# ScalarE reads all of the first tile's rows; VectorE's routing work and the first held weight loads change places

**Profile.** The page is one execution under the profiler, slowest core; times in us unless marked ns, Lnnn a source line. Parts: engine busy times, 40 slices in busy tenths (PEclk is TensorE's granted clock), DMA queues, the critical chain, the costliest instruction groups (busy, mean ns, idle before and its releaser), DMA issues.

```text
span 498.4 us, 8188 instructions
## 1 busy us (share of the span) xinstructions
PE 476.2 (96%) x3166; PEld 325.7 (65%) x3166; DVE 290.4 (58%) x550; ACT 194.5 (39%) x402; POOL 143.5 (29%) x206
## 2 busy tenths in 40 slices
PE   8999999999999999999999999999689999999993
PEld 4888788787788788768888888888232222223240
DVE  4889877889987877866474851466532321111201
ACT  6644134695777777763234321100012122111120
POOL 1208626559094000000000000000265544553121
PEclk9999999999999999999999999998899999999998
DMA  8570361220222022014457882956699999999932
GB/s 308 80 225 31 76 210 56 84 72 16 83 84 86 2 64 64 7 57 126 120 151 285 276 331 68 395 211 237 244 402 389 366 372 376 373 387 379 330 69 55
DMA packets 62057, 94.06 MB, mean 189 GB/s; under 512 B 13274, under 2 KB 45114, under 8 KB 62018
## 3 DMA queue, kind: packets, MB, share of 16 engines
q1 hardware_dynamic: 53840, 69.31, 40.4%
q10 hardware_dynamic: 4242, 15.75, 7.9%
q0 software_dynamic: 3936, 8.47, 6.8%
HBM read 86.10 MB, written 10.49 MB: 194 GB/s over the span
## 4 chain that ended last, share of the span: by engine, by line
PE 74%; DVE 13%; SPq 4%; ACT 4%; issue 2%; DMA 1%; POOL 0%; POOLq 0%; DVEq 0%; ACTq 0%
PE pj L2277 15%; PE pj L1866 10%; PE pj L1868 10%; PE pj L1867 10%; PE m_both L2314 8%; SPq L590 2%; PE tp L2219 2%; PE pj L2290 1%; DVE split L490 1%; PE m_both L1866 1%; PE m_both L1867 1%; PE sc_both L1867 1%; PE sc_both L1866 1%; PE m_both L1868 1%; PE sc_both L1868 1%
## 5 line engine op out<-in xcount | busy, mean ns | idle before, releaser
L1866 PE MATMUL pj<-h_high,split 128*128 128x512 f32 x192 | 76.7, 400 | 0.0
L1868 PE MATMUL pj<-h_high,split 128*128 128x512 f32 x192 | 74.9, 390 | 0.0
L1867 PE MATMUL pj<-h_low,split 128*128 128x512 f32 x192 | 74.8, 390 | 0.0
L687 POOL TENSOR_TENSOR rstd<-ssq,half_col 128x1 f32<-128x1 f32 x8 | 4.4, 553 | 196.0 <-DVE ssq L1167 183.1
L2277 PE MATMUL pj<-arena_front 128*32 128x512 f32 x408 | 56.2, 610 | 4.5 <-DVE arena_front L1775 4.3
L2277 PE MATMUL pj<-arena_back,arena_front 128*32 128x512 f32 x296 | 50.6, 594 | 1.8 <-ACT arena_front L1051 1.8
L1765 DVE SCALAR_TENSOR_TENSOR arena_back<-pj,rate_all,arena_back 128x256 f32<-128x256 f32 x11 | 5.3, 484 | 79.6 <-ACT arena_back L1079 79.6
L753 POOL DMA_INDIRECT arena_front<-h_rows,idx_quarters x40 | 40.3, 1008 | 19.3 <-issue 11.6
L490 DVE TENSOR_TENSOR split<-arena_front,split 128x2048 fp32r<-128x2048 f32 (+1 forms) x20 | 42.7, 2137 | 5.0 <-ACT split L471 5.0
L1866 PEld LDWEIGHTS pj<-h_high,split 128*128 128x128 f32 x192 | 36.1, 188 | 9.6 <-issue 2.3
L471 ACT ACTIVATE split<-arena_front 128x2048 fp32r<-128x2048 f32 (+1 forms) x20 | 34.8, 1742 | 18.3 <-PE sc_both L1868 10.9
(11 more groups left out here) (337 smaller groups left out, 1020.8 us busy)
## 6 DMA issues: line engine op xcount, KB each, us to landing
arena_front<-in_w_expert_up_dram SPq DMA_DIRECT2D x18, 1024.0 KB, 23.4
arena_back<-in_w_expert_up_dram SPq DMA_DIRECT2D x14, 1024.0 KB, 22.6
arena_front<-in_w_in_dram SPq DMA_DIRECT2D x12, 1024.0 KB, 5.4
arena_back<-in_w_expert_down_dram ACTq DMA_DIRECT2D x11, 1024.0 KB, 12.1
arena_back<-in_w_expert_down_dram SPq DMA_DIRECT2D x5, 1024.0 KB, 8.0
arena_front<-in_w_out_dram SPq DMA_DIRECT2D x4, 1024.0 KB, 6.0
arena_back<-in_x_dram SPq DMA_DIRECT2D x4, 512.0 KB, 6.1
arena_front<-in_w_ssm_glu_gate_dram SPq DMA_DIRECT2D x8, 256.0 KB, 2.7
```

Source lines behind the costliest of these rows:

```text
L1866: pe.matmul(dst, sh, mh, start=first and i == 0, stop=False)
L1867: pe.matmul(dst, sh, ml, start=False, stop=False)
L1868: ins = pe.matmul(dst, sl, mh, start=False, stop=last and i == len(terms) - 1)
```

**Starting point.**

| what | before |
|---|---|
| median of 3 runs | 499.25 us (498.96 to 500.09) |
| the profiled execution, its own time | 500.29 us |
| its span | 498.4 us |
| mean granted TensorE clock | 0.989 |
| PE busy | 476.2 us (96%) |
| DVE busy | 290.4 us (58%) |
| ACT busy | 194.5 us (39%) |
| POOL busy | 143.5 us (29%) |
| DMA | 94.06 MB, mean 189 GB/s |
| chain that ended last, by engine | PE 74%, DVE 13%, SPq 4%, ACT 4%, issue 2% |

**Task.**

```python
x = x + merged @ w_out[i]
h2 = rmsnorm(x, norm_ffn[i])
# hierarchical_moe(h2): t = h2, one row for each token
coarse = softmax(t @ w_coarse);  g_prob, g_idx = top_k(coarse, 1)
fine = (t @ w_fine).reshape(n_tok, N_GROUPS, EXPERTS_PER_GROUP)[arange(n_tok), g_idx]
top_vals, top_idx = top_k(fine, TOP_K)
top_w = softmax(top_vals) * g_prob            # gates of the two experts
gu = einsum('nd,edf->nef', t, w_up);  g_part, u_part = split(gu, 2)
act = silu(g_part) * u_part * gates[..., None]
x = x + einsum('nef,efd->nd', act, w_down)
```

**Change tried.** ScalarE applies both halves of the first tile's rows, and VectorE none. The rows' first half is collected in `mb[0]` instead of `tp[0]`. SyncE no longer waits for the stores of `h2_rows` before halves 5 to 7; the condition for halves 8 to 12 (the gather of tile 1 has landed) stays. On VectorE the gain of the last unit (which the store of `h2_rows` waits for) moves behind the ranking of the last tile, the picking of tokens for tile 2 moves behind the selections, and the reading of the token indices (which tile 1's gather waits for) moves behind the shares. On TensorE half a tile of `first_rows` takes the place of a filler (`spin`), and the order of `first_rows`, `count_places` and `place_tokens` changes.

```diff
--- before.py
+++ after.py
@@ -517,6 +517,7 @@
 
 
         idx_bank, share_bank, place_bank = sc[1][:, 2 * P:2 * P + 2 * NE], mb[0][:, 0:2 * 4 * NE], mb[1]
+        first_bank = [mb[0], tp[1]]
         over_bank = place_bank[0:1, TT * NE:TT * NE + 1]
 
         def load_down(eng, n):
@@ -632,8 +633,6 @@
             for n in range(ND):
                 load_down(sp, n)
             piece_used(sp, P_OUT + 2)
-            for t in range(TT):
-                sp.wait_ge(h2_stored[t], 16)
             for i in range(5, 8):
                 load_half(i)
             sp.wait_ge(gathered[1], 16)
@@ -1094,10 +1093,11 @@
             act.wait_ge(r_dve, 1)
             act.activation(below, below, ACT.Exp).then_inc(r_act, 1)
             act.wait_ge(small_loaded, 16 * 16)
-            act.wait_ge(xt_full, 1)
-            for k in range(DC // 2):
-                ins = act.activation(xgT[0][:, k, :], tp[0][:, k * P:(k + 1) * P], ACT.Copy, scale=gain_col[:, k:k + 1])
-            ins.then_inc(xt_done[0], 1)
+            for h in range(2):
+                act.wait_ge(xt_full, h + 1)
+                for k in range(DC // 2 * h, DC // 2 * (h + 1)):
+                    ins = act.activation(xgT[0][:, k, :], first_bank[h][:, (k % 4) * P:(k % 4 + 1) * P], ACT.Copy, scale=gain_col[:, k:k + 1])
+                ins.then_inc(xt_done[h], 1)
             for e in range(NT):
                 step(e)
             last_silu(0)
@@ -1697,17 +1697,18 @@
             choose(*BATCHES[1])
             turned2_piece(last, 0)
             row_piece(last, 1)
-            gained(1, TT - 1)
+            v.wait_ge(places_full, 2)
+            first_places(*BATCHES[1])
             turned2_piece(last, 1)
-            variance2(TT - 1)
             read_places(*BATCHES[1], 2)
-            pick_places(*BATCHES[1]).then_inc(pick_done, 1)
-            first_places(*BATCHES[1])
             choose(*BATCHES[2])
             select_first(*BATCHES[1])
+            variance2(TT - 1)
+            gained(1, TT - 1)
             v.wait_ge(places_full, 3)
             first_places(*BATCHES[2])
             select_first(*BATCHES[2])
+            pick_places(*BATCHES[1]).then_inc(pick_done, 1)
             read_places(*BATCHES[2], 3)
             pick_places(*BATCHES[2]).then_inc(pick_done, 1)
             mark(v.tensor_reduce(flag_f[:], place[:].rearrange("p k t -> p (k t)"), AX_X, ALU.max))
@@ -1719,12 +1720,6 @@
             tt(by_tile, by_tile, bc(rstd[:, TT:2 * TT].rearrange("p (t o) -> p t o", o=1), [P, TT, NG + NE]), ALU.mult
                ).then_inc(r_dve, 1)
 
-            v.wait_ge(idx_full, 1)
-            mark(read_tokens())
-            for j in range(SUBS):
-                mark(read_shared_tokens(j))
-            settle()
-            v.sem_inc(first_idx, 1)
             link(tt(rates, choice, bc(rstd[:, TT:2 * TT].rearrange("p (k t o) -> p k t o", k=1, o=1), [P, 2, TT, NE]), ALU.mult))
             link(v.tensor_copy(shares[:, :, :, :, 2], rates))
             mark(tt(shares[:, :, :, :, 3], rates, shares[:, :, :, :, 2].bitcast(F32), ALU.subtract))
@@ -1740,6 +1735,12 @@
             link(tt(counted, choice, bc(kept.rearrange("p t (k e) -> p k t e", k=1), [P, 2, TT, NE]), ALU.mult))
             link(v.tensor_copy(shares[:, :, :, :, 0], counted))
             tt(shares[:, :, :, :, 1], counted, shares[:, :, :, :, 0].bitcast(F32), ALU.subtract).then_inc(shares_done, 1)
+            v.wait_ge(idx_full, 1)
+            mark(read_tokens())
+            for j in range(SUBS):
+                mark(read_shared_tokens(j))
+            settle()
+            v.sem_inc(first_idx, 1)
             of_own = lambda x: x.rearrange("p (g n) -> p g n", g=NG)[:, :, 0:SUBS]
             for lane in range(LANES):
                 for r in range(LANES):
@@ -1770,10 +1771,6 @@
                 v.wait_ge(th_done, NT + n)
                 stt(act_e[1][:, cols], pj[1 - n][:, P:2 * P], rate_all[:, own(NT - 1):own(NT - 1) + 1], th_e[1][:, cols], ALU.mult, ALU.mult).then_inc(act_done, 1)
 
-            v.wait_ge(xt_full, 2)
-            v.wait_ge(small_loaded, 16 * 16)
-            tt(xgT[0][:, DC // 2:, :], tp[1][:].rearrange("p (k n) -> p k n", k=DC // 2),
-               bc(gain_col[:, DC // 2:].rearrange("p (k o) -> p k o", o=1), [P, DC // 2, P]), ALU.mult).then_inc(xt_done[1], 1)
             v.wait_ge(idx_full, 2)
             for q, dst in ((1, rate_all), (0, gate_all)):
                 mark(read_shares(dst, q))
@@ -2193,6 +2190,16 @@
 
                 return pe.matmul(over_bank, flag_f[:], ones[:, 0:1].bitcast(F32), start=True, stop=True, skip_group_check=True)
 
+            def first_rows(t, ks=range(DC)):
+
+                pe.wait_ge(sel_done, t + 1)
+                for k in ks:
+                    of_chunk = x2[:, t, :].rearrange("p (a n b) -> p a b n", n=P, b=2)[:, k // 2, k % 2]
+                    ins = pe.matmul(first_bank[k // 4][:, (k % 4) * P:(k % 4 + 1) * P], of_chunk, sel[:, t, :], start=t == 0 and k % 4 == 0,
+                                    stop=t == TT - 1 and k % 4 == 3, skip_group_check=True)
+                    if t == TT - 1 and k % 4 == 3:
+                        ins.then_inc(xt_full, 1)
+
             u = 2 * TT - 1
             pe.wait_ge(x2_done, 2 * (u - 1))
             out_piece(u, 0, first_k)
@@ -2206,29 +2213,17 @@
             turn_rows2(u, 0)
             out_piece(u, 1, last_k).then_inc(pj_full, 1)
             count_places(*BATCHES[1], 2)
-            spin(sc[1], 2)
+            first_rows(0, first_k)
             turn_rows2(u, 1)
             router(u)
-
-
-            def first_rows(t):
-
-                pe.wait_ge(sel_done, t + 1)
-                for k in range(DC):
-                    of_chunk = x2[:, t, :].rearrange("p (a n b) -> p a b n", n=P, b=2)[:, k // 2, k % 2]
-                    ins = pe.matmul(tp[k // 4][:, (k % 4) * P:(k % 4 + 1) * P], of_chunk, sel[:, t, :], start=t == 0 and k % 4 == 0,
-                                    stop=t == TT - 1 and k % 4 == 3, skip_group_check=True)
-                    if t == TT - 1 and k % 4 == 3:
-                        ins.then_inc(xt_full, 1)
-
-            pe.wait_ge(h2T_done, 2 * 2 * TT)
-            first_rows(0)
+            first_rows(0, last_k)
+            first_rows(1)
             count_places(*BATCHES[2], 3)
-            first_rows(1)
+            pe.wait_ge(pick_done, 1)
+            place_tokens(*BATCHES[0])
             first_rows(2)
-            for n in range(2):
-                pe.wait_ge(pick_done, n + 1)
-                place_tokens(*BATCHES[n])
+            pe.wait_ge(pick_done, 2)
+            place_tokens(*BATCHES[1])
             first_rows(3)
             pe.wait_ge(pick_done, 3)
             place_tokens(*BATCHES[2]).then_inc(idx_full, 1)
```

**Predicted.** TensorE was taken to set the end: 4.28 + 1.43 + 0.5 = 6.2 us won, about 1.2 us lost waiting for the last weights, net 5.0, so 499.25 - 5.0 = 494.2 us. Range 492.4 to 497.0, 8 chances in 10.

**Outcome.** The edit cost 1.3% of the run time.

The kernel after takes 507.37 us (median of 4 runs, 506.64 to 507.56), beside 499.62 us for the kernel before in the same comparison: a ratio of 1.0132 (95% interval 1.0101 to 1.0163), slower by 1.3%. The medians themselves lie 7.75 us (1.6%) apart. The profiled execution took 506.64 us, its span is 504.8 us against 498.4 us.

What follows compares the result with a forecast made beforehand.

Steps and rivals of the forecast that it cites:

- The idle 4.28 us: Tile 0's up-projection: TensorE's wait between its halves, for VectorE's second half of the rows, was to vanish, winning 4.28 us.
- the slow clock behind it: Second half of tile 0's up-projection: 32 instructions at granted clock 0.79 were to take 3.64 instead of 5.07 us, winning 1.43.
- First rows finish 0.5 us sooner: Before tile 0's up-projection: real work replacing TensorE's filler may let first rows finish 0.5 us sooner, an estimate.
- The DMA engines are full: Late weight stream: DMA engines full at 465 to 470 us (415 GB/s), thinning out only within 470 to 475 (161 GB/s).
- the stream behind tile 1's gather starts hardly earlier: Weight stream after tile 1's gather: claimed to start hardly earlier, so an early TensorE waits about 1.2 us for its last weights.
- Some 5 us of slack: Last tile: the last weight half was to land near 472 us and be needed near 477, some 5 us of slack.
- only 1.2 us of the lead are lost: End of the kernel: TensorE, 6.2 us early, was to wait about 1.2 us for its last weights, net gain 5.0 us.
- The strongest way to the other side: Later, contended store of last rows delays tile 1's gather and weight stream 6 us; about 500.5 us; chance of slower 0.05.

**Why the prediction was wrong.**

The prediction said 494.2 us (492.4 to 497.0) and faster at 0.91. The kernel took 507.37 us beside 499.62 us for the kernel before, a ratio of 1.0132.

The main cause: the kernel gives TensorE a lead of 7.97 us at the start of the expert stage, but that stage is bound by the DMA engines, and the lead makes the weights come later. The weights of the `up` step come in halves of 1 MB on SyncE's queue. Half 27, the last of the four that tile 9 needs, was complete at 461.1 us instead of 455.2, TensorE waited 9.6 us in all for such halves, and two slow stretches of its clock followed. Two runs show it: 8.26 us of useless matmuls in front of tile 1, with all edits in place, took the time from 507.37 to 500.04 us, and handing ScalarE both halves of the rows in the old kernel, with no other edit, took it from 499.25 to 507.42 us.

Point by point:

- *The idle 4.28 us and the slow clock behind it (1.43 us) go.* They went. ScalarE's second four copies started at 348.29, and tile 0's up-projection ran through in 7.06 us.
- *First rows finish 0.5 us sooner, an estimate.* Too small: the first up-projection started at 348.47 instead of 350.52, 2.05 us sooner. The granted clock in 340 to 350 us was 1.00 instead of 0.83. With it the lead was 7.97 us, not 6.2.
- *The DMA engines are full and the stream behind tile 1's gather starts hardly earlier.* Right, and it was the row to think further from: halves 8 and on were issued at 356.8 after and 356.3 before, since they are held until the gather has landed.
- *Some 5 us of slack, so only 1.2 us of the lead are lost.* This step failed, in two ways. First, the slack was mis-sized. The last half was taken to land near 472 us; in the trace it was complete at 475.1, and needed near 477, a slack of 2.0 us and not 5. Tile 9 was as tight: before, its second half of `up` was due at 453.73 + 3.45 = 457.2 us and half 27 was complete at 455.2, again 2.0 us. With these arrivals the lead of 7.97 us would still have left a gain of about 2 us, an estimate: the part of it that fits into the slack. Second, and this turned the gain into a loss, the arrival times of the weights were taken as fixed. They depend on TensorE: a down block, a gather and a scattered add are called for with every tile, at its pace, while the up halves stand up to 38 us deep in SyncE's queue. The lead put 1.08 MB of down blocks and 0.61 MB of rows ahead of half 27, and it came 5.9 us later; half 19, the last that tile 6 needs, came 12.4 us later (417.0 instead of 404.6). With the down blocks issued one tile later, and the same lead, half 27 came at 457.9 us and the kernel took 502.35 us.
- *The strongest way to the other side: the later store of the rows delays tile 1's gather by 6 us and the stream with it, 500.5 us.* The right end (TensorE starves in the late tiles) by the wrong road. The gather was issued at 352.56 instead of 352.15, and the halves behind it were issued 0.5 us later. And the whole loss came back in the old kernel with its old store, when ScalarE alone was given both halves of the rows (507.42 us).

The Trainium skill, in "DMA: Bandwidth & Descriptors", section "Queues, rings and completion order", says that each DMA engine goes round-robin between the queues that have work for it, a packet at a time. The trace agrees in what it can show: in the kernel after a down block, on ScalarE's queue, was complete some 12 us after its issue (median 11.9) and an up half, on SyncE's, 27 to 32 us (medians 26.8 and 31.7), in the same stretch on the same engines. The block issued at 448.32 was complete at 459.6 us, ahead of half 27, issued at 424.83 and complete at 461.1. So a request on the short queue passes those on the long one.

How the times add up, from span to span: the lead gives 7.97 us. The waits for halves take 9.6 us. The slow clock takes 3.35 us: 5.34 us for 32 instructions that took 3.62 us in the kernel with the 8.26 us of useless matmuls, and 4.41 us for 24 that took 2.78 there. That makes 9.6 + 3.35 - 7.97 = 5.0 us more; the measured difference is 6.4 us (504.8 - 498.4). Of the last 1.4 us, 0.4 come behind the start of the last tile (504.8 - 481.32 = 23.5 us, before 498.4 - 475.34 = 23.1); the rest is not assigned.

What was not settled: with the hold on halves 8 to 12 (they wait for tile 1's gather) taken out of the kernel after, it took 497.24 us. How much of that comes from the earlier stream and how much from the lead, which tile 1's late gather cut to 4.85 us, is open. No run had the earlier stream with the lead unchanged, and none had it in the old kernel.

**What to carry to other kernels.**

When a prefetched stream saturates the DMA engines and a second queue is fed at the pace of compute, arrival times aren't constants of the trace: time won upstream makes the compute-paced loads overtake the prefetched ones. Before a gap upstream is worth anything, list for each tile when its weights are complete and when it wants them, look for the smallest slack, and move the stream by as much as the compute: here the change cost some 8 us with the stream held, and the change together with an earlier stream (no hold on five halves) was 2 us faster than the old kernel (497.24 against 499.25). The earlier stream without the change was not run, so those 2 us are not shown to be the change's.

A kernel like the one before can be balanced on a wait: its 4.28 us of idle TensorE time was part of what kept tile 9 fed. Taking that idle time away, and nothing else, cost 8 us (507.42 against 499.25).

**What the runs showed of the hardware.**

- One load of 1 MB finishes unevenly over the 16 DMA engines in the stretch in which three queues are served. By the landing events of the kernel before, half 8, with little else under way, was complete on the first and the last engine at 360.9 and 361.1 us; half 27 at 446.6 and 455.2 us. The consumer waits for the last.
- Gathered and scattered rows cost more DMA time than their bytes say: until half 27 was complete in the kernel before, GpSimd's queue of gathers and scattered adds used 19.0% of the engines' time for 6.07 MB, and SyncE's queue of plain loads 54.2% for 24.91 MB, that is 0.32 and 0.46 MB for each per cent.
- The granted clock of TensorE fell to 0.50 (1.2 GHz) behind waits of 3.72 and 4.07 us (in 452.2 to 455.2 us and in 462.4 to 465.4 us of the kernel after) and stayed at 1.00 behind one of 0.73 us (452 to 460 us with 8.26 us of useless matmuls). A wait for data of this length costs more than itself: here 1.72 us over the next 32 instructions (5.34 instead of 3.62) and 1.63 us over the next 24 (4.41 instead of 2.78).
